# A decoder step on one core: the conditioning on four column groups, and a linear-attention recurrence that moves for two thirds of the tokens into the stretches in which experts are gathered

## The chip, the core and the metric

The kernel runs on one core of a Trainium2 chip. The core has a matrix engine (TensorE; PE in the profile, PEld for its weight loads), a vector engine (VectorE, DVE), an activation engine (ScalarE, ACT), a general engine (GpSimd, POOL) and an engine that issues transfers (SyncE, SP). The engines run their own instruction streams and meet by semaphores. A "bank" is one of the eight accumulators of 512 floats per partition (the array PS) that the matrix engine writes. The metric is the device time of one execution in microseconds (us).

## The reference

One layer runs for 1088 tokens: a prompt of 1024 and eight sequences of eight sample tokens. What matters here, cut to it:

```python
mod = (silu(c) @ w_ada + b_ada)                    # 9 conditions, 1024 -> 6 * 1024
h   = rms_norm(x, n_mix_pre) * (1 + sc1) + sh1
bg, cg, hin, q, k, v, r, ga, gb, alow = split(h @ w_in)
log_a = log_sigmoid(alow @ w_alpha + b_alpha) / 16
# gated linear attention, 4 heads, key 128, value 256, causal per token:
#   o_t = q_t exp(cum_t) S + sum_{j<=t} (q_t . k_j exp(cum_t - cum_j)) v_j
#   S  <- exp(cum_last) S + sum_j (k_j exp(cum_last - cum_j)) v_j^T
o = rms_norm(o, gla_norm_w) * silu(r)
merged = sigmoid(ga) * (conv branch @ w_proj_a) + sigmoid(gb) * (o @ w_proj_b)
x = x + g1 * rms_norm(merged @ w_out)
h2 = rms_norm(x, n_ffn_pre) * (1 + sc2) + sh2
# PEER: 8 heads pick 16 of 128*128 experts each: 128 experts per token
y = sum over the 128 experts of gate * gelu(u_tab[e] . h2) * v_tab[e]
```

The state S goes from one token to the next within a sequence, so the recurrence is serial along the prompt and independent between heads.

## The kernel before, in words

The tokens lie in nine tiles: eight of 128 prompt tokens and one of the 64 sample tokens. They are worked in the order prompt 0, prompt 1, sample, prompt 2 to 7 (`ORDER`), in three blocks of three tiles (`PARTS`): block 0 has 320 tokens, blocks 1 and 2 have 384.

The program runs through stages, one after another.

1. `condition_phase`: the product with `w_ada` in twelve chunks of 512 columns (2 MB of weights each, through three buffers), each chunk eight products over the 1024 inputs (L310) with the nine conditions as columns; then transposes (L302), a bias, and from chunk 4 on the scaling of one eighth of the normed input per chunk (`modulate`). Behind the last chunk, four lines of modulation values are turned (L324), copied (L288) and stored.
2. `heads_phase`: a loop over the four heads. Each pass projects q, k, v and the gate for all nine tiles; then the recurrence goes tile by tile: exponents of the summed gates (products with masks, L558 and L559, an exponential on ACT, L681), decayed queries and keys on DVE (L751 to L757), a transpose (L591) and eight products of scores in seven levels and a plain one (L597), their mask and sum on DVE (L775 to L785), results (L568, L572), and the new state (L579, L765). The projection r (48 groups of three products, L546 to L548) fills the matrix engine between the tiles, four groups a tile (`FILL`). Last come the squares and norm sums of all tokens (L633), a logarithm and an exponential (L172, L175), a sigmoid (L710), and the products with the norm and the gate.
3. For each block: `mix_phase`, `merge_phase`, `out_phase`, `norm_phase`, `keys_phase`, `pick_phase`, whose last part lists the experts of the block's tokens.
4. While block 1 runs its stages, the tokens of block 0 are gathered, and so on; the tokens of block 2 are gathered in `last_phase`, with nothing beside them.

A gathered token is one indirect transfer of 128 rows of 2048 floats (1 MB, L979 on POOL) into one of ten buffers, four tokens ahead. The matrix engine spreads the token's input over the partitions (L996, twice), DVE makes two half dots with it (L1057), ACT applies the gelu once for four tokens (L1031), DVE multiplies with the gates (L1077), and the matrix engine sums the weighted rows (L1015, four tokens at once, each in a column group of 32). These steps are written into the stages' instruction streams by hand: a stage has a number of places (turns), and `Turns` spreads its share of tokens over them. A block's tokens are shared over the six stages in proportion to `SHARES`; 24 of block 0's own tokens are gathered in its `pick_phase`.

The gather needs each step's partner in time: the spread of a half waits for the half dots before it, and the first half dots of a group wait for the gelu of the group before.

Of the kernel before, what the change touches and what calls it, by code (L numbers as in the profile page):

```python
# [6 lines left out]
F32 = mybir.dt.float32  # L7
# [6 lines left out]
P = 128  # L14
D = 1024
# [24 lines left out]
LATE = EARLY + NSEQ * LSEQ  # L40
NROW = 4
# [127 lines left out]
def norm_roots(nc, act, s, banks, root, eps, width=D, base=0):  # L169

    for bank, (t0, n) in zip(banks, TB):
        nc.scalar.activation(root[:, t0:t0 + n], bank[:, 0:n], ACT.Ln, bias=eps[:, 0:1],  # L172
                             scale=1.0 / width).then_inc(s["logged"], 1)
    act.wait_ge(s["logged"], base + len(TB))
# [5 lines left out]


def modulate(nc, step, out, src, rstd, tmp, gain, shift, done, chunks=range(KD)):

    for k in chunks:
        if k >= 1:
            step.eng.wait_ge(done, k)
        step(nc.vector.tensor_tensor(tmp[:, :], src[:, k, :], rstd[:, :], ALU.mult))
        for a, b in ((0, EARLY), (LATE, T)):
            nc.vector.tensor_scalar(out[:, k, a:b], tmp[:, a:b], gain[:, k, 0:1], shift[:, k, 0:1],
                                    ALU.mult, ALU.add)  # L190
        tail = tmp[:, EARLY:LATE].rearrange("p (s t) -> p s t", s=NSEQ)
        otail = out[:, k, EARLY:LATE].rearrange("p (s t) -> p s t", s=NSEQ)
        step(nc.vector.tensor_tensor(tail, tail, per_sequence(gain[:, k, 1:NC]), ALU.mult))
        nc.vector.tensor_tensor(otail, tail, per_sequence(shift[:, k, 1:NC]), ALU.add).then_inc(done, 1)


def condition_phase(nc, A, G):

    with Scope(nc, "cond") as sc:
        WN = 512  # L200
        NL = 6 * D // WN
        NBUF = 3
        h_hi, h_lo = G["h_hi"], G["h_lo"]
# [3 lines left out]
        sc_c = sc.sb("silu_c", [P, KD, NC])  # L207
        rows_mod = sc.sb("rows_mod", [NC, 2, WN])
# [5 lines left out]
        tmp = sc.sb("tmp", [P, T])  # L214
# [4 lines left out]
        sig, silu, w_used, r_out, t_mm, mod_out, own, ready, done, high, low, rows_ready = (sc.sem(n) for n in (  # L219
            "sig silu w_used r_out t_mm mod_out own ready done high low rows_ready").split())  # L220
# [4 lines left out]
        NF = WN // P  # L225

        @block.sync
        def _(sp):
            for dst, src in ((c, A["cond"]), (bias, A["ada_bias"]), (gains, A["gains"])):
# [8 lines left out]
            for k in range(KD):  # L238
                sp.wait_ge(done, k + 1)
                for part in PARTS:  # L240
                    sp.dma_start(A["h1"][part.index, :, k, 0:part.n], x[:, k, part.first:part.first + part.n]).then_inc(kept, 16)
            for q in range(NROW):
# [1889 lines left out]
```

## Time and profile before

| what | value |
|---|---|
| runs | 4566.28, 4568.08, 4570.18 us; median 4568.08 us |
| the profiled execution | span 4574.9 us (its own time) |
| PE busy | 3277.9 us (72% of the span) |
| DVE busy | 2488.2 us (54%) |
| POOL busy | 1648.0 us (36%) |
| ACT busy | 801.6 us (18%) |
| read from HBM and written | 1345.59 MB and 51.43 MB |
| conditioning, then heads | 0 to 137 us, then to 721 us |
| block 0 | to 1256 us |
| block 1, block 2 | to 2301 us, to 3530 us |
| `last_phase` | to 4575 us |

The stages are limited by different things, so the shares of the whole say little. What counts is read stage by stage: how busy each engine is there, the DMA share (the mean busy share of the core's 16 DMA engines) and what the waits name. Stage bounds were read from the first and last instructions of each function in the timeline, to about a microsecond. PEclk is the clock that the matrix engine was granted, as a share of full speed.

### The profile page before, as it was taken

The numbers are of one execution on the slowest core, as the hardware profiler recorded it, in microseconds if no ns is written. First come the engines' busy times: TensorE is split into PE (matmuls) and PEld (weight loads), VectorE is DVE, ScalarE is ACT, GpSimd is POOL, SyncE is SP. The second block draws the span as 40 slices with busy tenths as digits, with TensorE's granted clock in tenths as the row PEclk, the third lists the DMA queues.
The fourth block names the chain that finished last, engine by engine and source line by source line (L and its number), as shares of the span: only waits on it lengthen the run. The fifth ranks groups of instructions, "written<-read, shape, count | busy, mean of one in ns | idle before, by whom it ended". The sixth has DMA issues, their size and how long they took to land. (4 is left out here: it accounts for less than half of the span.)

```text
span 4574.9 us, 46652 instructions
## 1 busy us (share of the span) xinstructions
PE 3277.9 (72%) x15679; PEld 1680.7 (37%) x15679; DVE 2488.2 (54%) x7735; ACT 801.6 (18%) x1284; POOL 1648.0 (36%) x1379
## 2 busy tenths in 40 slices
PE   8899997736389666686678676667666667666666
PEld 2798896636056441341145344124210101111110
DVE  2245553126764445577755454557786555555554
ACT  2232333232014113110013211211000100000000
POOL 1211104523245444442345444344333333333332
PEclk9999998968589886897789888678765666666666
DMA  7211103533789889898889898999899999999998
GB/s 278 73 58 49 39 29 131 171 118 111 274 334 407 338 354 379 345 384 341 337 348 405 345 393 356 383 375 362 354 387 360 415 404 405 409 412 409 414 411 346
DMA packets 243430, 1400.14 MB, mean 306 GB/s; under 512 B 30661, under 2 KB 47685, under 8 KB 100986
## 3 DMA queue, kind: packets, MB, share of 16 engines
q0 software_dynamic: 156672, 1140.92, 62.1%
q1 hardware_dynamic: 86522, 256.22, 15.5%
q8 instruction: 131, 2.15, 0.2%
q14 instruction: 105, 0.86, 0.1%
HBM read 1345.59 MB, written 51.43 MB: 305 GB/s over the span
## 5 line engine op out<-in xcount | busy, mean ns | idle before, releaser
L1057 DVE CUSTOM_DVE_ANT_0 peer_uv<-peer_uv,all_PS 128x512 f32<-128x512 f32 x2176 | 1435.3, 685 | 1164.2 <-DMA peer_uv<-in_uv,peer_idx 804.8
L996 PE MATMUL all_PS<-peer_hT,peer_sel 96*128 96x512 bf16 x2176 | 1002.4, 484 | 1027.4 <-DVE peer_halves L1057 842.5
L979 POOL DMA_INDIRECT peer_uv<-in_uv,peer_idx x1088 | 1043.4, 959 | 1756.9 <-PE all_PS L1015 1379.6
L996 PEld LDWEIGHTS all_PS<-peer_hT,peer_sel 96*128 96x128 bf16 x2176 | 203.0, 102 | 2002.9 <-DVE peer_halves L1057 1632.6
L1015 PE MATMUL all_PS<-peer_uv,peer_zw 128*32 128x512 f32 x4352 | 871.7, 849 | 2.4 <-DVE peer_zw L1077 2.4
L867 POOL TENSOR_TENSOR flow_w_lo<-flow_w,flow_w_hi 128x1024 fp32r<-128x1024 f32 (+1 forms) x204 | 460.4, 2261 | 456.5 <-ACT flow_w_hi L860 455.9
L1031 ACT ACTIVATE peer_ge<-peer_pre 128x4 f32<-128x4 f32 x272 | 55.7, 205 | 2109.7 <-DVE peer_pre L1063 2109.6
L887 PE MATMUL all_PS<-mix_h_hi,flow_w_hi 128*128 128x384 f32 (+1 forms) x672 | 279.6, 416 | 32.2 <-POOL flow_w_lo L867 31.8
L860 ACT ACTIVATE flow_w_hi<-flow_w 128x1024 fp32r<-128x1024 f32 (+1 forms) x204 | 203.5, 1003 | 359.2 <-PE all_PS L889 110.7
L888 PE MATMUL all_PS<-mix_h_lo,flow_w_hi 128*128 128x384 f32 (+1 forms) x672 | 226.3, 337 | 0.0
L889 PE MATMUL all_PS<-mix_h_hi,flow_w_lo 128*128 128x384 f32 (+1 forms) x672 | 226.1, 336 | 0.0
L1015 PEld LDWEIGHTS all_PS<-peer_uv,peer_zw 128*32 128x32 f32 x4352 | 109.6, 128 | 281.1 <-issue 278.2
L887 PE MATMUL all_PS<-keys_h_hi,flow_w_hi 128*128 128x384 f32 (+1 forms) x384 | 174.8, 455 | 28.0 <-DVE keys_h_lo L1691 28.0
L1057 DVE DVE_READ_ACCUMULATOR2_ANT peer_halves<- 128x1 f32 x2176 | 179.3, 82 | 0.0
L887 PEld LDWEIGHTS all_PS<-mix_h_hi,flow_w_hi 128*128 128x128 f32 x672 | 133.4, 199 | 102.6 <-issue 69.8
L144 POOL CAST gla_w_hi<-gla_w 128x1024 fp32r<-128x1024 f32 x24 | 24.9, 1038 | 370.2 <-PE all_PS L548 288.7
L888 PEld LDWEIGHTS all_PS<-mix_h_lo,flow_w_hi 128*128 128x128 f32 x672 | 131.9, 196 | 6.5
L888 PE MATMUL all_PS<-keys_h_lo,flow_w_hi 128*128 128x384 f32 (+1 forms) x384 | 131.1, 341 | 0.0
L889 PEld LDWEIGHTS all_PS<-mix_h_hi,flow_w_lo 128*128 128x128 f32 x672 | 131.0, 195 | 0.0
L889 PE MATMUL all_PS<-keys_h_hi,flow_w_lo 128*128 128x384 f32 (+1 forms) x384 | 130.6, 340 | 0.0
L1414 PE MATMUL all_PS<-flow_w_hi,out_x_hi 128*128 128x256 f32 (+1 forms) x288 | 106.7, 370 | 23.8 <-DVE out_x_lo L924 21.1
L887 PEld LDWEIGHTS all_PS<-keys_h_hi,flow_w_hi 128*128 128x128 f32 x384 | 78.3, 204 | 80.9 <-issue 80.5
(290 smaller groups left out, 4670.4 us busy)
## 6 DMA issues: line engine op xcount, KB each, us to landing
cond_w<-in_w_ada SPq DMA_DIRECT2D x12, 2048.0 KB, 8.1
flow_w<-in_w_gate_ab SPq DMA_DIRECT2D x48, 512.0 KB, 7.1
flow_w<-in_w_query SPq DMA_DIRECT2D x48, 512.0 KB, 7.7
flow_w<-in_w_conv SPq DMA_DIRECT2D x36, 512.0 KB, 4.5
peer_uv<-in_uv,peer_idx POOLq DMA_INDIRECT x1088, 10.4
gla_w<-in_w_heads SPq DMA_DIRECT2D x24, 512.0 KB, 4.4
flow_w<-in_w_proj_b SPq DMA_DIRECT2D x24, 512.0 KB, 7.8
flow_w<-in_w_out SPq DMA_DIRECT2D x24, 512.0 KB, 8.4
```

Of the source, the lines that this page charges most:

```text
L144: nc.gpsimd.tensor_copy(hi, raw).then_inc(high, 1)
L860: nc.scalar.activation(self.hi[:, i % self.pairs, 0:nk], self.raw[:, i % self.raws, 0:nk], ACT.Copy).then_inc(self.high, 1)
L867: nc.gpsimd.tensor_tensor(self.lo[:, i % self.pairs, 0:nk], self.raw[:, i % self.raws, 0:nk], self.hi[:, i % self.pairs, 0:nk].bitcast(F32 ...
L887: nc.tensor.matmul(out, w_hi[:, k, :], x.hi[:, k, :], start=(k == 0), stop=False)
L888: nc.tensor.matmul(out, w_hi[:, k, :], x.lo[:, k, :], start=False, stop=False)
L889: last = nc.tensor.matmul(out, w_lo[:, k, :], x.hi[:, k, :], start=False, stop=(k == nk - 1))
L979: self.nc.gpsimd.indirect_dma_start(out=self.uv[:, n % self.NUV, :], out_offset=None, in_=self.A["uv"], in_offset=bass.IndirectOffsetOnAxi ...
L996: nc.tensor.matmul(PS[:, f, :], self.sel[:, c:c + 1].broadcast_to([3 * GR, P]), self.hT[:, g % self.NH, f * 512:(f + 1) * 512], start=True ...
L1015: last = nc.tensor.matmul(PS[j * GR:(j + 1) * GR, 2 + e, :], self.zw[:, z, GR - 1 - c:2 * GR - 1 - c], self.uv[:, n % self.NUV, D + e * 51 ...
L1031: nc.scalar.activation(self.ge[:, q % self.ND, :], self.pre[:, q % self.ND, :], ACT.Gelu_apprx_tanh).then_inc(M["gelled"], 1)
L1057: nc.vector.tensor_tensor_reduce(part, part, PS[:, f, :], 1.0, 0.0, ALU.mult, ALU.add, self.halves[:, d, f, e:e + 1]).then_inc(M["dotted"], 1)
L1414: nc.tensor.matmul(bank(j), x.hi[:, k, tok], w_hi, start=(k == 0), stop=False)
```

## The change

**Conditioning.** The product uses the matrix engine in four groups of 32 columns: input k goes to group k modulo 4, so a chunk's eight products fill four groups twice (`cond_cols`, padded to 32 columns with zeros). The four partial sums are added by the product that replaces the transposes (`folds`). From chunk 4 to chunk 7 two eighths of the input are scaled per chunk, the prompt's part on ACT; the four lines are written between chunks 7 and 11 instead of behind the last.

**Heads.** Projections, gates and r remain for all nine tiles. The recurrence, its norm and its gate product run only for the first three tiles (`NFRONT`); q, k, v, the gates and silu(r) of the six later tiles go to scratch memory, and the prompt's state too (`carry_s`). The filling work is dealt out anew (`FILL`), and four waits see to it that buffers were stored before they are written again.

**Blocks 1 and 2.** A new stage, `recur_phase`, opens them. It runs the recurrence of the block's three tiles and four heads in twelve units, each with three gather turns. `SHARES` begins with 100 for it, so it takes 57 of block 1's 296 tokens and 74 of block 2's 384; the six other stages keep 239 and 310. The gather's lists get a ring of six tiles in place of nine.

The diff, cut to its core:

```diff
@@ condition_phase
             for n in range(NL):
...
                 for k in range(KD):
-                    last = nc.tensor.matmul(PS[0:NC, n % 2, 0:WN], sc_c[:, k, :], w[:, n % NBUF, k, :],
-                                            start=(k == 0), stop=(k == KD - 1))
+                    j = k % 4
+                    last = nc.tensor.matmul(PS[j * CT:(j + 1) * CT, n % 2, 0:WN], sc_c[:, k, :], w[:, n % NBUF, k, :],
+                                            start=(k < 4), stop=(k >= 4), skip_group_check=True)
...
+                for k in here(n):
+                    act.wait_ge(normed, k + 1)
+                    for a, b in ((0, EARLY), (LATE, T)):
+                        nc.scalar.activation(x[:, k, a:b], tmp[:, k % 2, a:b], ACT.Identity, bias=shift[:, 0, k, 0:1],
+                                             scale=gain[:, 0, k, 0:1]).then_inc(mapped, 1)
@@ heads_phase
-        FILL = [KD] + [KD // 2] * (NT - 1) + [0, KD]
+        FILL = [10, 13, 13, 0, 12]
...
+            def inputs(i):
+
+                sp.wait_ge(M["q_out"], 3 * i + 3)
+                sp.dma_start(later("qkv", i)[:, :, :, 0:P], tiled(q[:, FT:T])).then_inc(M["qk_saved"], 16)
...
-                for t, n, kind in tiles:
-                    Q, K = Q2[t % 2], K2[t % 2]
+                for j, t, n, kind in here:
+                    Q, K = Q2[j % 2], K2[j % 2]
@@ recur_phase (new), matrix engine
+            for m in range(NU + 1):
+                if m < NU:
+                    gat.spread(pe, turns.upto(3 * m))
+                    pe.wait_ge(M["qk"], 3 * m + 3)
+                    pe.wait_ge(M["e_exp"], 3 * min(m + 2, NU))
+                    nc.tensor.transpose(bankE[:, 384:512], K[:, m % 2, LV, :], G["ident"][:, :]).then_inc(M["t_mm"], 1)
...
+                    gat.spread(pe, turns.upto(3 * m + 1))
+                    pe.wait_ge(M["t_out"], m + 1)
+                    if m + 2 < NU:
+                        exponents(m + 2, 0)
+                if m:
+                    results(m - 1)
+                if m < NU:
+                    gat.spread(pe, turns.upto(3 * m + 2))
+                if m + 2 < NU:
+                    exponents(m + 2, 1)
+                if m:
+                    state(m - 1)
+                if m + 2 < NU:
+                    exponents(m + 2, 2)
+                if m:
+                    squares(m - 1)
@@ recur_phase, ACT and DVE in a unit
+                    gat.gelu(act, turns.upto(3 * m + 1))
+                if m + 2 < NU:
+                    exps(m + 2, 0)
...
+                    gat.gelu(act, turns.upto(3 * m + 2))
+                if m + 2 < NU:
+                    exps(m + 2, 1)
+                    exps(m + 2, 2)
...
+                if m >= 2:
+                    finish(m - 2)
+                if m < NU:
+                    gat.dots(dve, turns.upto(3 * m + 1))
+                    gat.dots(dve, turns.upto(3 * m + 2))
...
+                if m + 2 < NU:
+                    decay(m + 2)
@@ hybrid_decoder
-SHARES = (94, 50, 38, 42, 90, 100)
+SHARES = (100, 94, 50, 38, 42, 90, 100)
...
+                    if part.index:
+                        recur_phase(nc, A, G, part, gat, marks[0], marks[1])
```

The exponents of a unit go through one bank (`bankE`) in three parts, each of which waits until ACT has emptied the part before.

The matrix engine late in the conditioning, before: a chunk's eight products have nine output rows (the conditions), then come four transposes, and the lines stand behind the last chunk.

```order
L310 MATMUL all_PS<-cond_w,cond_silu_c 9x512 x8
L302 MATMUL all_PS<-all_ident,cond_rows_mod 128x9 x4
L310 MATMUL all_PS<-cond_w,cond_silu_c 9x512 x8
L302 MATMUL all_PS<-all_ident,cond_rows_mod 128x9 x8
L324 MATMUL all_PS<-all_ident,cond_gate 9x128 x8
```

The same place of the changed kernel:

```order
L322 MATMUL all_PS<-cond_w,cond_cond_cols 32x512 x8
L302 MATMUL all_PS<-cond_folds,cond_rows_mod 128x9 x4
L314 MATMUL all_PS<-all_ident,cond_gain 9x128 x8
L302 MATMUL all_PS<-cond_folds,cond_rows_mod 128x9 x4
L314 MATMUL all_PS<-all_ident,cond_gate 9x128 x8
```

The products keep their count and have 32 output rows; three of the four lines moved ahead of the last chunk's turn.

The matrix engine in a tile of the recurrence before (in `heads_phase`; `gla_` names are that stage's): one tile's last product for the state, the six exponent products of the tile after next without a break, and the next tile's transpose and scores.

```order
L579 MATMUL all_PS<-gla_v,gla_kT 128x256
L558 MATMUL all_PS<-gla_sums,gla_g_hi 128x384
L559 MATMUL all_PS<-gla_sums,gla_g_lo 128x384
L558 MATMUL all_PS<-gla_sums,gla_g_hi 128x384
L559 MATMUL all_PS<-gla_sums,gla_g_lo 128x384
L558 MATMUL all_PS<-gla_sums,gla_g_hi 128x384
L559 MATMUL all_PS<-gla_sums,gla_g_lo 128x384
L588 ISA
L591 MATMUL all_PS<-all_ident,gla_Ss 128x128
L597 MATMUL all_PS<-gla_Ss 128x128 x7
L597 MATMUL all_PS<-gla_q,gla_k 128x128
```

A unit in the `recur_phase` of block 1 (L1040 spreads a gathered token, L1059 sums four of them; `recur_` names are the new stage's):

```order
L1463 MATMUL all_PS<-all_ident,recur_K 128x128
L1469 MATMUL all_PS<-recur_Q,recur_K 128x128 x7
L1469 MATMUL all_PS<-recur_qk 128x128
L1040 MATMUL all_PS<-peer_hT,peer_sel 128x512 x2
L1418 MATMUL all_PS<-recur_sums,recur_g_hi 128x384
L1419 MATMUL all_PS<-recur_sums,recur_g_lo 128x384
L1431 MATMUL all_PS<-recur_Qc,recur_S 128x128 x2
L1436 MATMUL all_PS<-recur_sT,recur_v 128x128 x2
L1040 MATMUL all_PS<-peer_hT,peer_sel 128x512 x2
L1059 MATMUL all_PS<-peer_uv,peer_zw 32x512 x4
L1040 MATMUL all_PS<-peer_hT,peer_sel 128x512 x2
L1059 MATMUL all_PS<-peer_uv,peer_zw 32x512 x4
```

The gather's products now stand between scores, exponents and results, and the unit's exponents are taken apart.

ACT in a unit of block 1 (L1075 is the gelu, L1521 and L1530 copies, L1502 the exponential of the exponents, L1534 the squares, L1547 and L1549 the norm's logarithm and exponential), with the loads of function tables:

```order
L1075 ACT_TABLE_LOAD [waits cond_sig]
L1075 ACTIVATE peer_ge<-peer_pre 128x4 [waits cond_w_in1]
L1502 ACT_TABLE_LOAD [waits gla_ob_saved]
L1502 ACTIVATE recur_E<-all_PS 128x384 [waits gla_normed]
L1530 ACTIVATE recur_o<-all_PS 128x256 [waits gla_rooted,recur1_ob_saved2]
L1534 ACTIVATE recur_sq<-recur_o 128x256 [waits gla_qk_saved,gla_masked]
L1502 ACTIVATE recur_E<-all_PS 128x384 [waits gla_normed] x2
L1495 ACTIVATE recur_g_hi<-recur_g 128x128 [waits recur1_g_in1,gla_normed]
L1547 ACT_TABLE_LOAD [waits gla_r_saved]
L1547 ACTIVATE recur_root<-all_PS,all_eps 128x128 [waits gla_qk_saved]
L1549 ACT_TABLE_LOAD
L1549 ACTIVATE recur_root<-recur_root 128x128 [waits gla_v_saved]
```

Before, none of the recurrence's functions stood beside a gelu; now a unit with a gelu has four table loads. Over the two new stages the changed kernel has 106 of them (49 and 57). Semaphores are numbered anew for each stage, so the names of waits here are those of other stages.

## Rows read from the trace of the kernel before

**Rows 1.** Page: span; the gather's DMA queue (packets, MB, share of 16 engines).

```profile
span 4574.9 us, 46652 instructions
...
q0 software_dynamic: 156672, 1140.92, 62.1%
```

**Rows 2.** Windows: us; PE, PEld, DVE, ACT, POOL busy; PEclk; DMA share; GB/s.

```profile
137.00:721.00 584.00, 536.01 (x3548) 500.99 (x3548) 272.08 (x452) 171.24 (x266) 83.35 (x50) 0.95 0.14 48
721.00:1256.00 535.00, 309.73 (x1891) 264.35 (x1891) 246.63 (x889) 145.41 (x221) 209.67 (x109) 0.76 0.48 166
1256.00:2301.00 1045.00, 746.57 (x3537) 378.74 (x3537) 618.75 (x2087) 188.98 (x294) 451.88 (x370) 0.82 0.90 356
2301.00:3530.00 1229.00, 871.67 (x4063) 395.58 (x4063) 756.41 (x2483) 200.11 (x320) 521.72 (x452) 0.80 0.94 374
3530.00:4575.00 1045.00, 701.60 (x2320) 107.88 (x2320) 555.25 (x1765) 61.65 (x144) 360.42 (x380) 0.65 0.98 399
```

**Rows 3.** Timeline of PE late in conditioning: start us, duration us, work.

```profile
101.89 7.04 PE L310 MATMUL all_PS<-cond_w,cond_silu_c 128*9 128x512 f32 x16
109.20 7.04 PE L310 MATMUL all_PS<-cond_w,cond_silu_c 128*9 128x512 f32 x16
```

**Rows 4.** Timeline of ACT: the conditioning's last instruction.

```profile
135.72 1.01 ACT L288 ACTIVATE cond_lines<-all_PS 9x1024 f32<-9x1024 f32 x1 [0.23 <-PE all_PS L324]
```

**Rows 5.** Window early in the conditioning, columns as in Rows 2.

```profile
12.00:24.00 12.00, 7.10 (x15) 1.31 (x13) 0.00 (x0) 2.59 (x3) 0.00 (x0) 1.00 1.04 429
```

**Rows 6.** Timeline of PE: weighted sums of four gathered tokens.

```profile
3100.37 1.06 PE L1015 MATMUL all_PS<-peer_uv,peer_zw 128*32 128x512 f32 x8
```

**Rows 7.** Timeline of PE: transpose that begins a tile, six tiles apart.

```profile
360.20 0.27 PE L591 MATMUL all_PS<-all_ident,gla_Ss 128*128 128x128 f32 x1
...
399.49 0.33 PE L591 MATMUL all_PS<-all_ident,gla_Ss 128*128 128x128 f32 x1
```

**Rows 8.** Timeline of PE: two neighbouring products of the filling work.

```profile
224.88 0.34 PE L548 MATMUL all_PS<-stream_h_hi,gla_w_lo 128*128 128x384 f32 x1
225.05 0.34 PE L546 MATMUL all_PS<-stream_h_hi,gla_w_hi 128*128 128x384 f32 x1
```

**Rows 9.** Timeline of PE: first and last products of a head's norm sums.

```profile
289.32 0.91 PE L633 MATMUL all_PS<-gla_q,all_ones 128*128 128x384 f32 x2 [0.57 <-DVE gla_Ss L797]
...
292.54 0.70 PE L633 MATMUL all_PS<-gla_k,all_ones 128*128 128x320 f32 x2
```

**Rows 10.** Timeline of DVE: one tile of the recurrence.

```profile
368.07 1.08 DVE L752 TENSOR_TENSOR gla_Ss<-gla_E,gla_q 128x896 f32<-128x896 f32 x1
...
370.47 1.22 DVE L775 TENSOR_TENSOR gla_soft<-all_PS,gla_pairs 128x1024 f32<-128x1024 f32 x1
...
372.91 0.29 DVE L785 TENSOR_TENSOR gla_sT<-gla_soft 128x128 f32<-128x128 f32 x1
...
373.12 0.47 DVE L765 SCALAR_TENSOR_TENSOR gla_S<-gla_S,gla_decayed,all_PS 128x256 f32<-128x256 f32 x1
```

**Rows 11.** Timeline of DVE: half dots of gathered tokens.

```profile
3103.65 0.69 DVE L1057 CUSTOM_DVE_ANT_0 peer_uv<-peer_uv,all_PS 128x512 f32<-128x512 f32 x1
...
3105.59 0.69 DVE L1057 CUSTOM_DVE_ANT_0 peer_uv<-peer_uv,all_PS 128x512 f32<-128x512 f32 x1
...
3107.65 0.69 DVE L1057 CUSTOM_DVE_ANT_0 peer_uv<-peer_uv,all_PS 128x512 f32<-128x512 f32 x1 [1.37 <-PE all_PS L996]
```

**Rows 12.** Lines of ACT: table loads that the gelu's line begins with.

```profile
L1031 ACT ACT_TABLE_LOAD x48 | 61.6, 1283 | 0.8
```

**Rows 13.** Timeline of ACT: logarithm, table load, exponential of a head's norm.

```profile
293.28 1.47 ACT L172 ACTIVATE gla_soft<-all_PS,all_eps 128x384 f32<-128x384 f32 x3 [5.63 <-PE all_PS L633]
294.77 1.28 ACT L175 ACT_TABLE_LOAD   x1
296.06 1.11 ACT L175 ACTIVATE gla_soft<-gla_soft 128x1088 f32<-128x1088 f32 x1
```

**Rows 14.** Timeline of ACT at the start of block 2.

```profile
2300.96 1.48 ACT L918 ACTIVATE mix_h_hi<-mix_h_raw 128x1536 fp32r<-128x1536 f32 x1 [16.29 <-DMA mix_h_raw<-scratch_h]
```

More of the change, by code:

```diff
@@ L179, in norm_sems @@
     return {n: sc.sem(tag + n) for n in ("squared", "summed", "logged", "rooted")}
[L182 to L194, printed above, removed]
 def condition_phase(nc, A, G):
@@ L225, in condition_phase @@
         NF = WN // P
+        FIRST = 2 * D // WN
+        here = lambda n: range(2 * (n - FIRST), 2 * (n - FIRST) + 2) if FIRST <= n < FIRST + KD // 2 else ()
+        rows_at = {5: GATE1, 7: SHIFT2, 9: GAIN2, 11: GATE2}
+        line = {q: i for i, q in enumerate(rows_at.values())}
+        assert NL == 12
         @block.sync
         def _(sp):
-            for dst, src in ((c, A["cond"]), (bias, A["ada_bias"]), (gains, A["gains"])):
+            for dst, src in ((c, A["cond"]), (folds, A["folds"]), (bias, A["ada_bias"]), (gains, A["gains"])):
                 sp.dma_start(dst[:], src).then_inc(small_in, 16)
@@ L316, in _ @@
                     norm_sums(nc, pe, ns, G["ones"], sq, [PS[:, b] for b in (4, 5, 6)], chunks=range(4 * n - 4, 4 * n))
+                if n - 2 in rows_at:
+                    put_row(rows_at[n - 2])
             transposes(NL - 1)
[L318 to L325 removed]
+            put_row(GATE2)
         @block.vector
@@ L417, in heads_phase @@
         tiles = [(t, rows(t), 0 if t < NT - 1 else 1) for t in range(NT)]
-        assert NT % 2
+        here = [(j, t, rows(t), 0 if t < NT - 1 else 1) for j, t in enumerate(ORDER[0:NFRONT])]
+        assert NFRONT % 2 and here[-1][1] == NT - 1
         PIECES = [(e, t0, n) for e in range(2) for t0, n in TB]
-        FILL = [KD] + [KD // 2] * (NT - 1) + [0, KD]
+        FILL = [10, 13, 13, 0, 12]
         filled = [sum(FILL[:j]) for j in range(len(FILL) + 1)]
@@ L701, in _ @@
-                output(*tiles[NT - 1])
-                emptied(NT + 1)
-                act.wait_ge(M["o_out"], NT * i + NT)
-                nc.scalar.activation(q[:, :], o[:, 0, :], ACT.Square)
-                nc.scalar.activation(k[:, :], o[:, 1, :], ACT.Square).then_inc(M["sq_ready"], 1)
+                for j, t, n, kind in here:
+                    if j >= 1:
+                        output(*here[j - 1])
+                        emptied(j)
+                        act.wait_ge(M["st_mm"], NSF * i + j)
+                    act.wait_ge(M["t_mm"], NFRONT * i + j + 1)
+                    nc.scalar.activation(kT[0:n, :], PS[0:n, 5, 0:DK], ACT.Copy).then_inc(M["t_out"], 1)
+                    if j + 2 < NFRONT:
+                        exps(*here[j + 2])
@@ L706, in _ @@
+                output(*here[-1])
+                emptied(NFRONT + 1)
+                act.wait_ge(M["o_out"], NFRONT * i + NFRONT)
+                nc.scalar.activation(q[:, 0:FT], o[:, 0, :], ACT.Square)
+                nc.scalar.activation(k[:, 0:FT], o[:, 1, :], ACT.Square).then_inc(M["sq_ready"], 1)
                 act.wait_ge(M["sums"], i + 1)
-                norm_roots(nc, act, {"logged": M["logged"], "rooted": M["rooted"]}, [bank(3), bank(4), bank(5)], flat,
-                           G["eps"], DV, 3 * i)
```

625 lines of the change are left out of this document (454 added, 171 removed).

## The prediction

> **What bounds the kernel now.** I read the page first, then the windows by stage, then single engines in the stages that the change touches. The page says that 1140.92 MB of about 1400 are gathered rows, over 1088 tokens 1.049 MB each [rows 1]. The windows show three regimes [rows 2]. In the heads the matrix engine is busy 536.01 of 584 us while the DMA share is 0.14: PE is the bound there, and work taken off PE comes back as time. In blocks 1 and 2 the DMA share is 0.90 and 0.94, with DVE at about 60% and PE at 71%: they go mostly at the gather's pace. In the last stage the share is 0.98 at 399 GB/s, so 1.049 MB take 2.63 us. The last stage keeps its 384 tokens and its 1045 us. So the question is what leaves the front (conditioning, heads), and what the new stage costs blocks 1 and 2 beyond the gather that they do anyway.
>
> **Conditioning.** A chunk's products take 7.04 us in a step of 7.31 (101.89 to 109.20), without a gap that anything else could use [rows 3]; PE sets the pace, twelve times. In the tail of the kernel PE already works in four column groups: eight products of 512 columns take 1.06 us [rows 6], so sixteen such products would take 2.1 instead of 7.04. Then the weights bind: twelve chunks of 2.1 MB and 4.5 MB of input make 29.6 MB, at the 429 GB/s that the window from 12 to 24 us shows [rows 5] 69 us. I begin at 2 us, which gives 71. Behind the last chunk comes a tail: before, its products begin at 109.20 + 7.31 and end near 123.5, and the stage's last instruction ends at 136.7 [rows 4], so 13 us. Three of four lines move ahead, but the scaling of the prompt's part goes to ACT, two eighths a chunk in chunks 4 to 7, and I leave 7 us for it. End near 91, **saving 46** (30 if ACT's steps come out twice as long again, 52 if they hide).
>
> **Heads.** From the transpose that begins a tile to the one six tiles later are 39.3 us [rows 7]. In it stand 24 groups of the filling product, three products each, 0.17 us apart [rows 8]: 12.3 us that stay. The other 27.0 go, per head. The norm sums take 3.9 us from the first to the end of the last [rows 9]; one pair for 320 columns stays, about 1.1, so 2.8 more. Against it: the filling is no longer spread four groups at a time, so its single bank is emptied five times a head with PE waiting, about 0.5 for ACT's copy (a 384-column instruction took 1.47 / 3 [rows 13]) and a hand-over each way; I take 0.7 each, 3.5 (0 to 6). That leaves 26.3 a head, 105 for four, and 3 for the last head's shorter products on DVE: **108 saved** (95 to 120). The new stores, some 3 MB a head against a DMA share of 0.14, hide; if not, the four new waits delay the next head's first copies.
>
> **Relief in the six old stages.** They keep 239 and 310 tokens of 296 and 384: 131 fewer. Blocks 1 and 2 do the same work but for 88 tokens, and their times differ by 1229 - 1045 = 184 us [rows 2]: 2.09 us a token. 131 times 2.09 is **274 saved**. The lower bound comes from block 0: 535 us [rows 2] with 24 tokens (63 us at 2.63) leave 472, times 384 / 320 tokens 566; so block 1 pays (1045 - 566) / 296 = 1.62, and 131 of them 212. The upper bound is the pace of 2.63, 345.
>
> **The new stage.** A unit's own work on DVE can be read from a tile before [rows 10]: decayed queries and keys from 368.07 to 370.47, 2.4 us, with the little copy 2.5; mask, sums and transposed scores from 370.47 to 373.12, 2.65; the state 0.47. The norm and gate products of 256 columns I take as 1.05, from the 0.47 and 0.29 of these rows; a subtraction 0.2. Together 6.9. A token's half dots: from 3103.65 to the end at 3106.28 are four of them, two tokens [rows 11], 1.32 each, with the sums and weights at four tokens' end 1.42. A unit has 4.75 tokens in block 1 and 6.2 in block 2: 13.6 and 15.7 us of DVE without any gap. The gather's transfers alone, 2.63 a token, would be 12.5 and 16.2.
>
> But a unit is a chain. On PE, spreads of gathered tokens stand ahead of the scores, and DVE's mask product waits for all eight of them: about 1.2 us. Dots wait for spreads in the trace of before (1.37 us at 3107.65 [rows 11], over four tokens); I take 0.35 a token. The exponents pass a single bank in three parts, PE, ACT, PE, ACT, PE, ACT, and only then DVE's next decay starts, some 0.5 to 1 us late. That makes 17 to 18 us for five tokens. ACT's table loads come on top: the order shows four in a unit with a gelu, 106 in all, and one takes 1.283 us [rows 12], so 136 us of ACT. Two lie behind a norm that has slack. The pair around a gelu that falls between the first and second part of the exponents is on the chain, 3.1 us with its gelu; in about a third of the units that is so. I take 18.5 us a unit in block 1, and 21 in block 2 for its 1.4 tokens more.
>
> What is late next when ACT is late: DVE's weights for the group before, hence the weighted sums on PE, hence a free buffer, hence the next transfer; with ten buffers the transfers stand still in part of every unit.
>
> At either end of the stage nothing overlaps. Before, the first instruction of block 2 waited 16.29 us for its input [rows 14]. The new stage loads masks first, then needs copies and two units' exponents; I take 24 at the start and 6 at the end. So it costs 12 x 18.5 + 30 = 252 and 12 x 21 + 30 = 282, **534 lost**. The lower end is a unit without any load on its chain, 16.8 on average, 462; the upper a late gelu in every unit, 22.8, 606.
>
> A rule was weighed here. In the rows the logarithm of 293.28 ends where its table load begins, 294.77, and the exponential begins at 296.06, 1.29 later [rows 13]: a switch costs its load and nothing else, which is what the sum takes. The Trainium skill, page "ScalarE: Activation LUTs", section "What ACT_TABLE_LOAD costs", adds a drain of about 1.38 us to a load of about 1.28. By that page the 106 switches would hold ACT for 282 us instead of 136; the trace agrees with the load and does not show the drain.
>
> **Sum.** 534 - 274 - 108 - 46 = 106 us lost. The profiled span of 4574.9 stands 6.8 above the runs' median of 4568.08; the differences are carried over to the median: 4568 + 106 = **4674 us**. All hangs on the unit: the gains of 428 pay for (428 - 60) / 24 = 15.3 us a unit.
>
> **The rivals.**
> A, the other side: the units hide in the gather. Queued instructions of the engines overlap better than my walk, and the stages go at the transfers' pace: 131 tokens of 1.049 MB, and 16.5 MB that SP's queue brings and stores for 24 units (q, k, v, gates, r, masks in; results out), are 154 MB, 359 us at 429 GB/s [rows 5] and 386 at 399 [rows 2]; with 30 us of ends in which the transfers stand, 389 to 416. The time is 4568 - 428 + 389 to 416, 4529 to 4556, say 4543. For it: a DMA share of 0.90 and more in old stages that are as densely woven [rows 2]. Against it: DVE stood near 60% there, and here its gapless 13.6 and 15.7 us a unit would leave it almost no wait on PE and ACT. It decides at 15.3 us a unit. Chance 0.21; between it and the forecast, no change, 0.07.
> B, the forecast: 0.55.
> C, the tokens were cheaper in the old stages than the slope says: 212 in place of 274, 4736. For it: the pick and norm stages are dense on DVE. Against: DMA shares of 0.90 and 0.94. Chance 0.08.
> D, a table switch costs more than its load, as much again (1.28 us [rows 12]), for two switches in each of 24 units on the chain: 61 us, 4735. Against it stands the gapless change of tables [rows 13]. Chance 0.06. The page named above gives 1.38 for it, by which it would be 66.
> E, the conditioning does not do what it says: the four groups run one after another, sixteen products keep 7.04 us, and the 46 stay: 4720. Against it: 1.06 us for eight [rows 6]. Chance 0.03.
>
> **Range and chances.** From A's lower part, 4525, to 4770: B with its cost at the upper end is 4746, and C or D on top of the forecast lie below that. B's own range is 4610 to 4746. What is left out is the rest of A below 4525 and mishaps together above 4770, no more than 2 in 10. About 0.2% (9 us) is what a measurement of this kernel can tell from no change. Faster 0.21, same 0.07, slower 0.72 (B, C, D, E).
>
> **What the changed profile would show.** Conditioning: chunk steps of 5 to 6 us under a DMA share near 1, end near 91. Heads: about 113 us a head on PE, in place of 140. The new stages: 252 and 282 us long, DMA share near 0.65, 0.75 in the second, DVE near 65%, its waits named after PE's scores and ACT's exponentials; 18.5 and 21 us from one state product to the next. The old stages of block 1 near 926, of block 2 near 1074. The last stage unchanged. Wrong would make it: units of 15 us or less; old stages that keep their length; heads whose fill waits for its bank much longer than 0.7; a conditioning that still steps by 7.

## The result, and the profile after

The changed kernel takes 4663.94 us (4656.17 to 4673.68, four runs) against 4569.13 us for the kernel before in the same session. The ratio is 1.0201, with a 95% interval of 1.018 to 1.0222: the change makes the kernel slower by 95 us. The forecast was 4674, slower. The sign and the mechanism came out. That the size came within 10 us is in good part luck: two terms of the sum were wrong by 76 and 44 us in opposite directions, and two smaller ones by 16 and 6.

The page of the changed kernel (the span, and the gather's queue with packets, MB and share):

```profile
span 4671.9 us, 47506 instructions
...
q0 software_dynamic: 156672, 1140.92, 61.0%
```

The gather moves the same 1140.92 MB; its share of the span falls from 62.1% [rows 1] to 61.0%. Nothing was added to it, it is only spread over a longer time.

The windows of the changed kernel by stage, cut where a stage's first transfer is issued; columns as in [rows 2]. In order: heads, block 0, the new stage of block 1, its old stages, the new stage of block 2, its old stages, the last stage.

```profile
109.60:589.00 479.40, 430.87 (x2724) 396.63 (x2724) 119.36 (x212) 115.41 (x186) 82.39 (x50) 0.92 0.22 74
589.00:1122.50 533.50, 311.49 (x1889) 265.96 (x1890) 244.97 (x889) 145.32 (x221) 207.59 (x107) 0.76 0.48 165
1122.50:1388.80 266.30, 175.19 (x782) 92.55 (x782) 157.30 (x425) 108.00 (x173) 56.19 (x57) 0.72 0.69 260
1388.80:2283.40 894.60, 655.75 (x3199) 361.59 (x3199) 543.25 (x1830) 184.70 (x278) 399.80 (x313) 0.84 0.89 348
2283.40:2595.40 312.00, 198.78 (x888) 98.07 (x889) 180.07 (x501) 119.92 (x186) 71.67 (x74) 0.76 0.74 280
2595.40:3626.10 1030.70, 740.52 (x3621) 376.26 (x3621) 642.68 (x2150) 194.08 (x299) 455.79 (x380) 0.82 0.94 370
3626.10:4671.90 1045.80, 706.06 (x2320) 107.93 (x2320) 555.27 (x1766) 61.71 (x145) 359.17 (x380) 0.65 0.99 400
```

Cut in the same way, the stages of the kernel before are 139.7 (conditioning), 581.4, 530.7, 1044.9, 1230.5 and 1047.7 us long. So, against the forecast:

| term | forecast, us | measured, us | from |
|---|---|---|---|
| conditioning | -46 | -30 | 109.6 against 139.7 |
| heads | -108 | -102 | 479.4 against 581.4 |
| block 0 | 0 | +3 | 533.5 against 530.7 |
| the new stages | +534 | +578 | 266.3 + 312.0 |
| old stages of blocks 1 and 2 | -274 | -350 | 894.6 against 1044.9, 1030.7 against 1230.5 |
| last stage | 0 | -2 | 1045.8 against 1047.7 |
| sum | +106 | +97 | spans 4671.9 and 4574.9 |

Each row rests on one trace of either kernel. In the traces of the experiments below, stages with the same code differ: the first new stage is 266.3, 264.0 and 264.5 us long, the second 312.0, 313.4 and 311.9, but block 1 with all its 296 tokens 1044.9, 1037.2, 1036.0 and 1034.0, and the heads of before 581.4, 591.1 and 590.4, the last two behind the new conditioning. So terms of the old stages are good to about 10 us, those of the new ones to about 3.

The reader is to see the DMA share in the third and fifth row: 0.69 and 0.74, between neighbours of 0.89 and 0.94. In the new stages the gather is not at its pace, and DVE, the busiest after PE, is busy for 157.30 of 266.30 us. No engine is full.

One unit on DVE, from one state product to the next (timeline of DVE in block 1's new stage; behind the brackets, idle time before the instruction and what ended it):

```profile
1241.74 0.47 DVE L1619 SCALAR_TENSOR_TENSOR recur_S<-recur_S,recur_decayed,all_PS 128x256 f32<-128x256 f32 x1
1245.88 0.15 DVE L1570 COPY recur_decayed<-recur_E 128x1 f32<-128x1 f32 x1 [3.67 <-ACT recur_E L1502]
...
1248.56 0.68 DVE L1101 CUSTOM_DVE_ANT_0 peer_uv<-peer_uv,all_PS 128x512 f32<-128x512 f32 x1
...
1255.04 1.23 DVE L1599 TENSOR_TENSOR recur_prod<-all_PS,recur_pairs 128x1024 f32<-128x1024 f32 x1 [3.68 <-PE all_PS L1469]
...
1258.68 0.68 DVE L1101 CUSTOM_DVE_ANT_0 peer_uv<-peer_uv,all_PS 128x512 f32<-128x512 f32 x1
...
1262.19 0.68 DVE L1101 CUSTOM_DVE_ANT_0 peer_uv<-peer_uv,all_PS 128x512 f32<-128x512 f32 x1
...
1263.54 0.48 DVE L1619 SCALAR_TENSOR_TENSOR recur_S<-recur_S,recur_decayed,all_PS 128x256 f32<-128x256 f32 x1 [0.65 <-PE all_PS L1444]
```

It takes 21.8 us. The rows of L1101 are half dots of gathered tokens. In this unit DVE waits 3.67 us for the last exponential and 3.68 us for the last score; before the scores stand, on PE, the spreads and sums of gathered tokens. All units of a stage together give 17.8 us from state to state in block 1 (1183.5 to 1379.0, eleven steps) and 21.4 in block 2 (2350.3 to 2586.1). Forecast were 18.5 and 21. The last step of the eleven, behind which no unit follows, is only 6.3 and 4.5 us; the ten before it are 18.9 and 23.1 on average. What DVE waited for in those eleven steps of block 2 (instruction, releaser, us in total, times, longest):

```profile
DVE peer_uv L1101 <- PE all_PS L1040: 28.5, 16, 4.4
DVE recur_prod L1599 <- PE all_PS L1469: 28.3, 9, 4.9
DVE recur_decayed L1570 <- ACT recur_E L1502: 15.6, 9, 2.9
DVE recur_S L1619 <- PE all_PS L1444: 8.8, 6, 2.6
```

With DVE's 146 us of work they account for nearly all of the 236 us: spreads 28.5, scores 28.3, exponentials 15.6, states 8.8. In the same stretch PE's spreads wait for DVE's half dots in turn, and POOL, which issues the transfers, waits for PE's weighted sums, whose end frees a buffer:

```profile
PE all_PS L1040 <- DVE peer_halves L1101: 62.5, 38, 4.0
POOL peer_uv L1023 <- PE all_PS L1059: 157.6, 15, 13.2
```

The transfers wait for the engines here, for 157.6 of 236 us.

### The profile page after: what moved, and what is told of

It reads as the page before. It is cut to its first block and busy times, and to the rows that moved or that the text cites. A ratio compares the mean times of both kernels' runs of the same rounds, so it can differ in the third digit from the quotient of the medians.

```text
span 4671.9 us, 47506 instructions
## 1 busy us (share of the span) xinstructions
PE 3288.8 (70%) x15791; PEld 1733.7 (37%) x15791; DVE 2475.6 (53%) x7816; ACT 975.3 (21%) x1543; POOL 1655.2 (35%) x1379
## 3 DMA queue, kind: packets, MB, share of 16 engines
q0 software_dynamic: 156672, 1140.92, 61.0%
## 5 line engine op out<-in xcount | busy, mean ns | idle before, releaser
L1101 DVE CUSTOM_DVE_ANT_0 peer_uv<-peer_uv,all_PS 128x512 f32<-128x512 f32 x2176 | 1435.7, 684 | 1078.6 <-DMA peer_uv<-in_uv,peer_idx 661.3
L1040 PE MATMUL all_PS<-peer_hT,peer_sel 96*128 96x512 bf16 x2176 | 999.2, 486 | 1026.1 <-DVE peer_halves L1101 818.2
L1040 PEld LDWEIGHTS all_PS<-peer_hT,peer_sel 96*128 96x128 bf16 x2176 | 207.0, 103 | 1960.6 <-DVE peer_halves L1101 1579.5
L1059 PE MATMUL all_PS<-peer_uv,peer_zw 128*32 128x512 f32 x4352 | 857.1, 835 | 2.7 <-DVE peer_zw L1121 2.7
L1075 ACT ACTIVATE peer_ge<-peer_pre 128x4 f32<-128x4 f32 x272 | 55.8, 205 | 1907.0 <-DVE peer_pre L1107 1746.4
L930 PE MATMUL all_PS<-mix_h_hi,flow_w_hi 128*128 128x384 f32 (+1 forms) x672 | 269.0, 400 | 35.5 <-POOL flow_w_lo L910 28.8
L1059 PEld LDWEIGHTS all_PS<-peer_uv,peer_zw 128*32 128x32 f32 x4352 | 108.5, 127 | 282.6 <-issue 279.6
L1101 DVE DVE_READ_ACCUMULATOR2_ANT peer_halves<- 128x1 f32 x2176 | 178.7, 82 | 0.0
```

The costliest lines, as they stand in the source:

```text
L930: nc.tensor.matmul(out, w_hi[:, k, :], x.hi[:, k, :], start=(k == 0), stop=False)
L1040: nc.tensor.matmul(PS[:, f, :], self.sel[:, c:c + 1].broadcast_to([3 * GR, P]), self.hT[:, g % self.NH, f * 512:(f + 1) * 512], start=True ...
L1059: last = nc.tensor.matmul(PS[j * GR:(j + 1) * GR, 2 + e, :], self.zw[:, z, GR - 1 - c:2 * GR - 1 - c], self.uv[:, n % self.NUV, D + e * 51 ...
L1075: nc.scalar.activation(self.ge[:, q % self.ND, :], self.pre[:, q % self.ND, :], ACT.Gelu_apprx_tanh).then_inc(M["gelled"], 1)
L1101: nc.vector.tensor_tensor_reduce(part, part, PS[:, f, :], 1.0, 0.0, ALU.mult, ALU.add, self.halves[:, d, f, e:e + 1]).then_inc(M["dotted"], 1)
```

## The experiments

Ratios are to the kernel before, run beside each. The changed kernel's is 1.0201.

**The two parts alone.** The first kernel is the one before with the new conditioning, the second the changed one with the old conditioning.

Their diffs are the change's hunk of `condition_phase` (with the new input `folds`) and all its other hunks; the line that tells them apart:

```diff
-                    last = nc.tensor.matmul(PS[0:NC, n % 2, 0:WN], sc_c[:, k, :], w[:, n % NBUF, k, :],
+                    last = nc.tensor.matmul(PS[j * CT:(j + 1) * CT, n % 2, 0:WN], sc_c[:, k, :], w[:, n % NBUF, k, :],
```

> The kernel before with the new conditioning alone. In the two traces the conditioning ends at 109.6 instead of 139.7 us, and everything behind it has the bounds that it had. Theory: the 30 us come back whole, 4539 us, ratio 0.9934. Rival: the front's gain is lost behind it (the first transfers of the heads or of block 0 start into a busier stretch), 4569, ratio 1.000.

> The changed kernel with the conditioning of before: the moved recurrence alone. Theory: the two parts of the change add up, so 4664 + 30 = 4694 us, ratio 1.027. Rival: the parts help each other (the earlier front also shortens the heads), less than 4680.

Measured: 0.993 (0.9913 to 0.9946), 4544.65 us, and 1.0268 (1.0246 to 1.029), 4700.61 us. The parts add up: -0.7% and +2.7% make the 2.0% of the whole. Over the whole kernel the conditioning gives its 30 us back; the moved recurrence alone costs 123.

**The new stages without tokens.**

```diff
-SHARES = (100, 94, 50, 38, 42, 90, 100)
+SHARES = (0, 94, 50, 38, 42, 90, 100)
```

> The changed kernel with the share of the new stages set from 100 to 0: no token is gathered there, the six old stages gather all 296 and 384. It measures a unit by itself, and what a token costs in either place. Theory 1 (a unit is a chain of its own work and the tokens woven into it): a unit takes 8 to 9 us without tokens, the new stages about 12 x 8.5 + 50 = 152 us each, and the old stages go back to 1045 and 1230 us, so the profile's span is 4672 - 578 + 304 + 350 = 4748. Rival 2 (the new stages go at the transfers' pace, a token costs the same 2.67 us there as elsewhere): the new stages take 578 - 350 = 228 together and the span stays at 4672. Rival 3 (the table loads of ACT set the unit, the norm's two stay): units of 13 us, stages of 206 each, 4856.

Measured, in one execution: a span of 4684.3 us. The windows of the two new stages:

```profile
1124.30:1251.20 126.90, 81.57 (x444) 63.51 (x444) 81.17 (x168) 73.41 (x135) 0.00 (x0) 0.81 0.24 74
2285.20:2407.20 122.00, 75.29 (x444) 57.48 (x444) 81.18 (x168) 73.30 (x135) 0.00 (x0) 0.88 0.25 76
```

and DVE in a unit there, from one state product to the next (timeline of DVE):

```profile
1157.24 0.47 DVE L1619 SCALAR_TENSOR_TENSOR recur_S<-recur_S,recur_decayed,all_PS 128x256 f32<-128x256 f32 x1
1158.32 0.15 DVE L1570 COPY recur_decayed<-recur_E 128x1 f32<-128x1 f32 x1 [0.60 <-ACT recur_E L1502]
...
1161.00 1.22 DVE L1599 TENSOR_TENSOR recur_prod<-all_PS,recur_pairs 128x1024 f32<-128x1024 f32 x1
...
1164.73 0.48 DVE L1619 SCALAR_TENSOR_TENSOR recur_S<-recur_S,recur_decayed,all_PS 128x256 f32<-128x256 f32 x1
```

Without tokens a unit takes 7.5 us (1157.24 to 1164.73; 7.66 and 7.31 on average), almost gapless on DVE, and the stages 126.9 and 122.0, of which about 35 each are ends. The old stages are back at 1034.0 and 1230.5 (1044.9 and 1230.5 before). So the 57 tokens cost (266.3 - 126.9) / 57 = 2.45 us each in the new stage and would cost (1034.0 - 894.6) / 57 = 2.45 in the old ones; in block 2 the 74 tokens are 2.57 against 2.70. Rival 3, with 13 us a unit, falls. Theory 1 had the unit right to a microsecond, but its span was 64 us too long; by the time alone rival 2 did better: moving a token from one kind of stage to the other changes next to nothing. Of a token's 2.45 and 2.57 us, DVE's own work is (157.30 - 81.17) / 57 = 1.34 and (180.07 - 81.18) / 74 = 1.34; the rest is waits. Read so, the new stages are 249 us of bare recurrence that nothing hides, as if it had been put between the tokens and not beside them.

**Is it the transfers?** Rival 2's reason was the pace of the transfers. In this kernel a token gathered for the new stages brings only 32 of its 128 rows, so these tokens' results are formed from old rows.

```diff
-            self.nc.gpsimd.indirect_dma_start(out=self.uv[:, n % self.NUV, :], out_offset=None, in_=self.A["uv"],
-                                              in_offset=bass.IndirectOffsetOnAxis(ap=self.idx[:, u % self.NIDX, at:at + 1], axis=0)
+            self.nc.gpsimd.indirect_dma_start(out=self.uv[0:self.few, n % self.NUV, :], out_offset=None, in_=self.A["uv"],
+                                              in_offset=bass.IndirectOffsetOnAxis(ap=self.idx[0:self.few, u % self.NIDX, at:at + 1], axis=0)
@@ recur_phase
+        gat.few = P // 4
...
+        gat.few = P
```

> The changed kernel, in whose new stages a gathered token brings 32 of its 128 rows (so those tokens' sums are formed from old rows): a quarter of the transfer, the same instructions. Rival 2 (transfers set the pace of a token in the new stages): units fall from 17.8 and 21.4 us to DVE's gapless 13.6 and 15.7. Theory 1 (the in-order chain sets it): 17 to 17.8 and 20 to 21.4, and the old stages keep their 895 and 1031.

Measured, in one execution: a span of 4668.7 us. The windows over the same eleven steps of either block, of the changed kernel and then of this one:

```profile
1183.50:1379.00 195.50, 139.19 (x652) 76.41 (x652) 128.71 (x350) 89.05 (x142) 46.83 (x47) 0.78 0.75 283
2350.30:2586.00 235.70, 157.61 (x734) 82.25 (x734) 146.12 (x407) 96.80 (x152) 58.43 (x60) 0.78 0.77 296
```

```profile
1183.50:1379.00 195.50, 137.86 (x654) 75.70 (x653) 128.73 (x349) 88.56 (x143) 43.29 (x47) 0.78 0.35 89
2350.30:2586.00 235.70, 154.00 (x722) 77.63 (x722) 143.74 (x403) 95.87 (x149) 52.90 (x60) 0.77 0.36 89
```

The DMA share halves from 0.75 and 0.77 to 0.35 and 0.36, the units stay at 17.8 and 21.5 us. Rival 2 falls: in the new stages the transfer is not what a token costs. In the old stages the price lies near the pace of 2.63 us at DMA shares of 0.89 and 0.94, but no run made the transfers shorter there; that the transfer sets it there, and that the equal price is a coincidence, is argued and not shown.

**The table loads.** In the new stages the gelu and the norm's logarithm and exponential become copies (the norm and the gelu are left out there).

```diff
-                    nc.scalar.activation(root[:, :], bankR[:, 0:P], ACT.Ln, bias=G["eps"][:, 0:1], scale=1.0 / DV).then_inc(M["logged"], 1)
+                    nc.scalar.activation(root[:, :], bankR[:, 0:P], ACT.Copy, scale=1.0 / DV).then_inc(M["logged"], 1)
...
-                    nc.scalar.activation(root[:, :], root[:, :], ACT.Exp, scale=-0.5).then_inc(M["rooted"], 1)
+                    nc.scalar.activation(root[:, :], root[:, :], ACT.Copy, scale=0.5).then_inc(M["rooted"], 1)
@@ Gather
+        self.act_fn = ACT.Gelu_apprx_tanh
...
-                nc.scalar.activation(self.ge[:, q % self.ND, :], self.pre[:, q % self.ND, :], ACT.Gelu_apprx_tanh).then_inc(M["gelled"], 1)
+                nc.scalar.activation(self.ge[:, q % self.ND, :], self.pre[:, q % self.ND, :], self.act_fn).then_inc(M["gelled"], 1)
@@ recur_phase
+        gat.act_fn = ACT.Copy
...
+        gat.act_fn = ACT.Gelu_apprx_tanh
```

> The changed kernel, in whose new stages the gelu, the norm's logarithm and its exponential are plain copies (so the norm and the gelu there are left out), which need no function table: 104 of the 106 table loads are gone, the number of instructions stays. Theory 1 (a unit is a chain through PE, DVE and ACT, of which only the pair of loads around a late gelu is a part): 1 to 3 us a unit, 24 to 72 us, 4592 to 4640. Rival 3 (the loads set the unit): 104 x 1.28 = 133 us, 4531. Rival 4 (PE and DVE hide them): 4664.

Measured: 1.0174 (1.0156 to 1.0191), 4655.72 us. ACT in the two new stages (windows):

```profile
1120.60:1374.80 254.20, 165.87 (x782) 88.06 (x782) 156.89 (x425) 44.84 (x125) 57.17 (x57) 0.76 0.73 272
2269.20:2578.00 308.80, 203.51 (x888) 98.90 (x888) 180.27 (x501) 45.83 (x130) 75.93 (x74) 0.75 0.75 283
```

ACT's work falls from 108.00 and 119.92 us to 44.84 and 45.83, by 137 us together; the stages get 12 and 3 us shorter. That lies between theory 1's lower end of 24 and rival 4's nothing: with the loads 137 us of ACT's work went, and 15 us of time came back. A unit of block 1 goes from 17.8 to 16.8 us, one of block 2 stays at 21.4; the second stage's 3 us are within what such lengths differ by anyway.

**The order inside a unit.**

```diff
-                    gat.spread(pe, turns.upto(3 * m))
                     pe.wait_ge(M["qk"], 3 * m + 3)
...
                     last.then_inc(M["s_mm"], 1)
+                    gat.spread(pe, turns.upto(3 * m))
                     gat.spread(pe, turns.upto(3 * m + 1))
@@ DVE, likewise
                 if m < NU:
-                    gat.dots(dve, turns.upto(3 * m))
                     dve.wait_ge(M["s_mm"], m + 1)
...
+                    gat.dots(dve, turns.upto(3 * m))
                     gat.dots(dve, turns.upto(3 * m + 1))
```

> The changed kernel with another order inside a unit: the transpose and the scores come before the unit's first gather turn on the matrix engine, the mask and sums before it on DVE, the copy of the keys before it on ACT. Theory 1 (a unit is a chain in which PE and DVE wait for each other because both go in order): DVE's waits for the scores (28.3 us in block 2's units, 11.5 in block 1's) mostly go, 1 to 2 us a unit, 24 to 48 us less than the changed kernel, ratio to the kernel before 1.010 to 1.015. Rival 2 (a token takes 2.5 us there because the transfers go at that pace): no difference, 1.020.

Measured: 1.0157 (1.0132 to 1.0183), 4645.72 us, about 20 us better than the changed kernel, just short of the 24 to 48 forecast. The new stages take 259.9 and 297.5 us (6 and 15 less). DVE's waits in block 2's eleven steps:

```profile
DVE peer_uv L1101 <- PE all_PS L1040: 38.5, 28, 4.3
DVE recur_decayed L1570 <- ACT recur_E L1502: 16.1, 9, 2.9
DVE recur_prod L1598 <- PE all_PS L1468: 7.0, 5, 2.9
```

The wait for the scores falls from 28.3 to 7.0 us, and half of it comes back as a wait for spreads, 38.5 instead of 28.5: on PE the spreads now come behind the scores.

**Tokens at the start.**

```diff
-        turns = Turns(lo, hi, 3 * NU)
+        turns = Turns(min(lo + 4, hi), hi, 3 * NU)
...
+            gat.gelu(act, turns.before())
             act.wait_ge(M["small_in"], 48)
```

> The changed kernel, in whose new stages four more tokens are gathered right at the start, while the masks load (the gelu there comes ahead of the copies of the masks); the units get four tokens fewer. In the trace of the changed kernel the transfers stand still for some 16 us of the start of each new stage. Theory 1 (a unit's time is its own work and 2.1 to 2.2 us a token in order): 4 x 2.1 = 8 us leave the units of each stage, and of the start only what the masks do not cover comes back: 8 to 16 us less in all, ratio 1.017 to 1.018. Rival: the start is itself a chain and grows by what the units lose, 1.020.

Measured: 1.0168 (1.015 to 1.0186), 4650.77 us; the new stages take 250.8 and 305.2, 16 and 7 less, more than the 8 to 16 forecast. The interval reaches to 1.0186, so the whole-kernel ratio sets it apart from 1.0201 only weakly; the stage lengths are what shows it.

**The conditioning's missing 16 us.** The kernel with the new conditioning alone, with POOL's subtraction moved to DVE (the line; its loop and waits move with it):

```diff
-                nc.gpsimd.tensor_tensor(h_lo[:, k, :], x[:, k, :], h_hi[:, k, :].bitcast(F32), ALU.subtract)
+                nc.vector.tensor_tensor(h_lo[:, k, :], x[:, k, :], h_hi[:, k, :].bitcast(F32), ALU.subtract)
```

> The kernel before with the new conditioning alone, and the low parts of the normed input (a subtraction on POOL in the trace, 2.9 us each) on DVE instead. In the changed kernel's trace a product of 64 columns on DVE takes 2.4 us while POOL subtracts and 0.23 otherwise, and chunks 4 to 7 step by 8.2 us. Theory: the two engines hinder each other, steps fall to about 6.2, the conditioning ends 8 us earlier, 0.9915 of the kernel before (0.993 with the new conditioning alone). Rival: ACT's work (5.9 us a chunk) and the weights' transfers set the step, 0.993.

Measured: 0.9907 (0.9886 to 0.9929), 4532.03 us; the next stage's first transfer leaves at 101.8 us instead of 109.8 with the new conditioning alone, the 8 us expected. The same conditioning ended between 106.8 and 109.8 us in the seven traces that have it, and with this edit at 101.8 and 102.1 (this kernel and the last one below), so 5 to 8 us are gained; the steps fell to 6.2 as forecast. By the ratios alone the two conditionings are barely apart; the stage's end shows the difference. This is the fastest of the kernels tried, faster than the kernel before and the changed one. DVE's small products in the changed kernel, first with POOL idle, then with POOL in its subtraction (timelines of DVE and of POOL):

```profile
60.07 0.23 DVE L365 TENSOR_TENSOR cond_tmp<-cond_tmp,cond_gain 128x64 f32<-128x64 f32 x1
...
63.98 2.41 DVE L365 TENSOR_TENSOR cond_tmp<-cond_tmp,cond_gain 128x64 f32<-128x64 f32 x1
66.43 2.43 DVE L366 TENSOR_TENSOR cond_x<-cond_tmp,cond_shift 128x64 f32<-128x64 f32 x1
```

```profile
62.82 5.96 POOL L257 TENSOR_TENSOR stream_h_lo<-cond_x,stream_h_hi 128x1088 fp32r<-128x1088 f32 x2 [60.93 <-ACT stream_h_hi L288]
```

The small products do not run more slowly, they wait: the second ends at 68.86, just behind POOL's second subtraction at 68.78. All seven that begin while POOL subtracts end 0.08 us after that subtraction does.

**All three edits on the changed kernel.** The three diffs above (scores first, tokens at the start, subtraction on DVE) together.

> The changed kernel with the three edits together: scores first in a unit, four tokens first in a new stage, low parts of the normed input on DVE in the conditioning. Theory 1: they add up, 20 + 8 to 16 + 12 us less than the changed kernel, 4616 to 4624 us, ratio to the kernel before 1.010 to 1.012: still slower, since 24 units of 7.5 us bare and two stages' ends are not hidden by anything. Rival: with its order mended the recurrence hides behind the gather and the ratio falls below 1.

Measured: 1.0095 (1.007 to 1.012), 4621.13 us, with new stages of 255.7 and 283.6 us. The gains roughly add up and don't suffice: the two new stages are 39 us shorter together, where scores first gave 21 and tokens first 23. Stage by stage they do not add: the first is no shorter than with tokens first alone (250.8), the second is 28 shorter, where the two edits gave 15 and 7.

## Why the prediction was right, and where its sum was not

**What bounds the kernel** held. The heads got 102 us shorter and PE's work there fell by 105; that is 25.5 a head against 27 forecast (26.3, and 3 for the last head's products). The last stage kept its length.

**The forecast's mechanism** held: the new stages are in-order chains through PE, ACT and DVE, in which the gather falls behind its pace; the transfers and the table loads are not what sets them. The quarter transfers and the copies show both. The walk's terms are in DVE's waits of the eleven steps (blocks 1 and 2): 1.0 and 2.6 us a unit for scores, forecast 1.2; 1.1 and 1.4 for the exponentials, 0.5 to 1; 0.52 and 0.48 a token for spreads, 0.35; the walk lacked the wait for the state's product, 1.1 and 0.8. Moving the scores ahead took one of these waits away and gave 20 us; that order sets all of the rest is argued. One rival is open: with tokens beside it the matrix engine was granted 0.72 and 0.76 of its clock in these stages, without them 0.81 and 0.88, so part of a token's price may be the clock; no run held the clock constant. Rival A is refuted with its own condition: it decided at 15.3 us a unit, and the units take 17.8 and 21.4 (with the measured gains of 482 and ends of 108 us the line is at 15.6). The text's lower end for B, 4610, is a slip: its own 462 gives 4602, and nothing hangs on it.

**The relief in the old stages was mis-sized**: 350 instead of 274, 2.6 to 2.7 us a token, just above the upper bound of 345 that the text gave. The step that failed took the slope from two different blocks (88 tokens, 184 us). The blocks don't differ by tokens alone: after the change block 2's old stages do 310 tokens in 1030.7 us, while block 1's did 296 in 1044.9 before. Within one block the difference is 150.3 / 57 = 2.64 and 199.8 / 74 = 2.70, or 2.45 in block 1 from the kernel without tokens in the new stages. What makes block 1 dearer was not tried. So rival C, a smaller relief, went the wrong way.

**The new stages were mis-sized the other way**: 578 instead of 534. The units came out nearly as said, but by two errors: bare they take 7.5 and not the nearly 9 that the walk had, and a token in them costs (17.8 - 7.7) / (47 / 11) = 2.4 and (21.4 - 7.3) / (60 / 11) = 2.6 us, not the 1.8 of dots and spread wait. The ends failed: 30 us a stage were taken, and beyond twelve units 53 and 55 are there. Bare, they are 35; the rest is there only with tokens, which the sum left out of the ends. The start of the changed kernel's first new stage shows it (timelines of ACT and of PE):

```profile
1134.79 1.16 ACT L1507 ACTIVATE recur_sums<-recur_E 128x1152 fp32r<-128x1152 f32 x1 [9.73 <-DMA recur_gnorm<-in_gla_norm]
```

```profile
1122.53 1.01 PE L1040 MATMUL all_PS<-peer_hT,peer_sel 96*128 96x512 bf16 x2 [10.95 <-PEq L114]
1136.95 0.69 PE L1418 MATMUL all_PS<-recur_sums,recur_g_hi 128*128 128x384 f32 x1 [13.41 <-ACT recur_pairs L1508]
```

PE stands from the first spread to the masks, 13.41 us, and the gather with it; the first state product comes 61 us after the stage's first transfer (1122.5 to 1183.5), without tokens 33.

**The conditioning was mis-sized**: 30 and not 46, the lower bound. The products do go four at a time, sixteen records in 1.92 us instead of 7.04 [rows 3], so rival E falls:

```profile
53.89 1.92 PE L322 MATMUL all_PS<-cond_w,cond_cond_cols 128*32 128x512 f32 x16
```

But 7 us for ACT's scaling were too few: chunks 4 to 7 step by 8.2 us, because DVE's products for the sample wait for POOL. Of the missing 16 us, 5 to 8 came back with that one line moved. The sum also let the weights flow at 429 GB/s from end to end. In the trace they do not: a new chunk waits until PE has used an old one, and PE has the norm sums of the input in between (L167, 7.56 us from 43.55 on). The window from 40 to 56 us, columns as in [rows 2]:

```profile
40.00:56.00 16.00, 15.81 (x91) 7.80 (x90) 0.39 (x2) 8.81 (x11) 0.00 (x0) 1.00 0.49 169
```

At a DMA share of 0.49 these 16 us lose about 8; no run moved the norm sums.

**The rule on table loads**: in the changed kernel the squares, the load and the gelu follow without a gap (ACT, timeline of the same unit):

```profile
1240.47 0.42 ACT L1534 ACTIVATE recur_sq<-recur_o 128x256 f32<-128x256 f32 x1
1240.90 1.28 ACT L1075 ACT_TABLE_LOAD   x1
1242.20 0.20 ACT L1075 ACTIVATE peer_ge<-peer_pre 128x4 f32<-128x4 f32 x1
1242.42 1.28 ACT L1502 ACT_TABLE_LOAD   x1
1243.71 0.49 ACT L1502 ACTIVATE recur_E<-all_PS 128x384 f32<-128x384 f32 x1
```

The square ends at 1240.89, the load begins at 1240.90, the gelu at 1242.20 and the exponential's load at 1242.42. The Trainium skill, page "ScalarE: Activation LUTs", section "What ACT_TABLE_LOAD costs", has a drain of about 1.38 us beside the load; none shows here, and 253 of the trace's 260 loads begin within 0.06 us of the end of the instruction ahead. Rival D falls, and the runs add that even the loads themselves are hidden for the most part, 15 us of time for 137 of ACT's.

**Why the move loses** can now be said in three numbers. Woven between projections, six tiles of the recurrence cost 102 us over four heads, 4.3 a tile and head, where PE was the bound and DVE was busy for 272.08 of 584 us [rows 2]. Alone they cost 249, 7.5 each and two stages' ends. And the 131 tokens gathered among them cost 578 - 249 = 329 us, 2.5 each, against 350 in the old stages (339 by the run without tokens): the gather hides almost nothing of the recurrence.

## What to carry to other kernels

Work that is hidden behind a bound engine costs only that engine's share; moved to a stage of its own it costs its whole chain. Before such a move, set the share of the other work to zero and time the bare chain: if chain and partner add up, they don't overlap, whatever the busy shares say. The price of a unit of work in a stage is read from one stage with more and less of it, not from two stages that seem alike.

## What was not expected of the hardware

A DVE product of 128 x 64 elements takes 0.23 us, and up to 2.5 us when it begins while POOL subtracts 128 x 1088 elements: it ends 0.08 us after POOL does, seven times of seven. Turned round, DVE's products of 128 x 1088 keep their 1.28 us, but each that runs beside POOL began first, and there POOL's subtraction took 3.49 and 2.96 us instead of 2.5. So in this trace whichever began first went on, and the other lost time. Moved to DVE, POOL's subtraction takes 1.29 us there, and the small products stay at 0.23. The matrix engine was granted 0.72 and 0.76 of its clock in the two new stages on average, below the 0.84 and 0.82 of the old stages behind them and the 0.81 and 0.88 of the new stages without tokens; what a constant clock would give there was not tried.
